# Expert weights in fourteen places, five expert groups made four, and the last expert gathering its own tokens

### What is the reference?

```python
def _moe(h, router, w1, w3, w2):            # h: 256 x 1024; 8 experts, inner width 3584
    ...
    top_v, top_i = lax.top_k(logits, TOP_K)  # TOP_K = 2
    top_w = jax.nn.softmax(top_v, axis=-1)
    ...
    for e in range(N_EXPERTS):
        y = y + gates[:, e:e + 1] * _swiglu(hf, w1[e], w3[e], w2[e])
    return y.reshape(b, t, d)

def second_block(x, ...):
    ...
        h = rms_norm(x, norm_mix[l])
        qa, ka, va, u, qm, km, vm, gates = split_in(h @ w_in[l])
        ...
        ys = s5_ssm(u, ...)   # h_t = a h_(t-1) + b u_t, complex; uses powers of a's phase
```

### What does the change do?

The number of places goes from 12 to 14, in the loop too; two of them are the context halves of X and H. The GpSimd table, which lay there, is now begun when four of the last fourteen halves have been used, by two copies on VectorE, and its scratch lies where places 2 and 3 are. The 64-token expert joins the group of the 96-token one before it. The last expert's tokens are gathered at the start of its own pass, and the group before it is flushed and scattered there too, before its first half instead of behind its second; no gather for a following pass is made any more. Some semaphores are merged to make room for two new ones.

```diff
-PLACES = 12
+PLACES = 14
+CTX_PLACES = (0, 1)
+REGION_PLACES = {2: 23808, 3: 21760, 4: 25856, 11: 17664, 12: 19712}
+RING_PLACES = {2: 2, 3: 0, 4: 1}
+TABLE_PLACES = 4
...
-          Group(5, (MIDDLE,), (2, 3), (0, 1), (4, 5), (6, 7), (0, 1, 4, 5), (2, 3), (2, 2), 2),
-          one(6, LOW, (0,), (2,), (4,), (6,), put_parts=2))
-LAST = one(7, MIDDLE, (0, 1), (2, 3), (4, 5), (6, 7))
+          Group(5, (MIDDLE, LOW), (2, 3, 6), (0, 1, 7), (4, 5, 4), (6, 7, 2), (0, 1, 4, 5), (2, 3, 4), (2, 3, 2), 3))
+LAST = one(7, MIDDLE, (0, 1), (2, 3), (4, 5), (6, 7), put_parts=3)
...
-LOOP_PLACES = [(STATIC_HALVES + j) % PLACES for j in range(7)]
+LOOP_PLACES = [(STATIC_HALVES + j) % PLACES for j in range(PLACES)]
...
         def half_place(p):
 
-            if p in (1, 2, 0, 9, 10):
-                at = {0: 25856, 1: 23808, 2: 21760, 9: 17664, 10: 19712}[p]
-                return region[:, at:at + HALF]
+            if p in CTX_PLACES:
+                return (X, H)[p][:, 1, :, :].rearrange("p k t -> p (k t)")
+            if p in REGION_PLACES:
+                return region[:, REGION_PLACES[p]:REGION_PLACES[p] + HALF]
...
-            first_free = {1: (s_e_ready, 1), 2: (s_qr_ready, 2), 3: (s_q_ready, MLA_HEADS // 2), 5: (s_wo_ready, 4),
-                          7: (s_wo_ready, 8), 11: (s_htok_t, 4)}
+            first_free = {3: (s_qr_ready, 2), 5: (s_q_ready, MLA_HEADS // 2), 7: (s_wo_ready, 4),
+                          9: (s_wo_ready, 8), 13: (s_htok_t, 4)}
...
-                    if m >= 7:
-                        used = n - 7 + 1
-                    elif i:
-                        used = n - 7 + 1
-                    else:
-                        used = n - PLACES + 1
-                    half(e, m, LOOP_PLACES[m % 7], used)
+                    half(e, m, LOOP_PLACES[m % PLACES], n - PLACES + 1)
...
                 n = len(parts)
+                if grp is LAST:
+                    gather(g, grp)
+                    scatter(g, previous, grp.scatter)
                 pe.wait_ge(s_xg_ready, g + 1)
...
-                    if at == FLUSH_AT and previous:
+                    if at == FLUSH_AT and previous and grp is not LAST:
                         scatter(g, previous, grp.scatter)
...
-                    if at == grp.downs() + GATHER_AFTER:
+                    if at == grp.downs() + GATHER_AFTER and following:
...
-                    if at == FLUSH_AT and previous:
+                    if at == (0 if grp is LAST else FLUSH_AT) and previous:
                         flush_even(previous, hv)
+                    if at == 0 and grp is LAST:
+                        tokens(g, grp)
...
+            dve.wait_ge(s_half_used, n_loop * HALVES + (STATIC_HALVES - PLACES + TABLE_PLACES))
+            dve.tensor_copy(rot_re[:, :, 0], cos1)
+            dve.tensor_copy(rot_im[:, :, 0], sin1).then_inc(s_table_begun, 1)
...
-            pool.wait_ge(s_lat_ready, 6)
-
-            pool.tensor_copy(rot_re[:, :, 0], cos1)
-            pool.tensor_copy(rot_im[:, :, 0], sin1)
+            pool.wait_ge(s_x_updated, X_MIX1)
+            pool.memset(y_T, 0.0).then_inc(s_y_zero, 1)
+
+            pool.wait_ge(s_table_begun, 1)
             n = 1
```

More of the change, by code:

```diff
@@ L388, in build @@
         s_mixer_in = sem("mixer_in")
-        s_ssm_in = sem("ssm_in")
         s_ones_ready = sem("ones_ready")
-        s_gate_in = sem("gate_in")
+        s_gate_u_in = sem("gate_u_in")
         s_val_in = sem("val_in")
         s_v_in = sem("v_in")
-        s_u_in = sem("u_in")
         s_silu_zero = sem("silu_zero")
@@ L412, in build @@
         s_z_ready = sem("z_ready")
-        s_mh_hi = sem("mh_hi")
+        s_tile_hi = sem("tile_hi")
         s_weights_hi = sem("z_hi")
@@ L416, in build @@
         s_heads_in = sem("heads_in")
+        s_ssm_in = sem("ssm_in")
         s_values_hi = sem("bo_hi")
@@ L442, in build @@
         s_ffn_hi = sem("ffn_hi")
-        s_ffn_h_hi = sem("ffn_h_hi")
         s_ffn_lo = sem("ffn_lo")
@@ L485, in build @@
         s_place_in11 = sem("place_in11")
+        s_place_in12 = sem("place_in12")
+        s_place_in13 = sem("place_in13")
         s_half_used = sem("half_used")
@@ L507, in build @@
         s_ssm_expanded = sem("ssm_expanded")
+        s_table_begun = sem("table_begun")
         s_e_ready = sem("e_ready")
@@ L529, in build @@
         s_wout_ready = sem("wout_ready")
-        s_n_hi_ready = sem("n_hi_ready")
         s_n_lo_ready = sem("n_lo_ready")
@@ L540, in build @@
         place_in = [s_place_in0, s_place_in1, s_place_in2, s_place_in3, s_place_in4, s_place_in5, s_place_in6,
-                    s_place_in7, s_place_in8, s_place_in9, s_place_in10, s_place_in11]
+                    s_place_in7, s_place_in8, s_place_in9, s_place_in10, s_place_in11, s_place_in12, s_place_in13]
         psum = ctx.enter_context(nc.psum_tensor("psum", [P, 8, 512], F32))
@@ L572, in half_place @@
         def half_place(p):
-            if p in (1, 2, 0, 9, 10):
-                at = {0: 25856, 1: 23808, 2: 21760, 9: 17664, 10: 19712}[p]
-                return region[:, at:at + HALF]
+            if p in CTX_PLACES:
+                return (X, H)[p][:, 1, :, :].rearrange("p k t -> p (k t)")
+            if p in REGION_PLACES:
+                return region[:, REGION_PLACES[p]:REGION_PLACES[p] + HALF]
             if p == PLACES - 1:
                 return H[:, 0, :, :].rearrange("p k t -> p (k t)")
-            return ring[:, {3: 2, 5: 0, 7: 1}[p - (p + 1) % 2], HALF * ((p + 1) % 2):HALF * ((p + 1) % 2) + HALF]
+            return ring[:, RING_PLACES[(p - 1) // 2], HALF * ((p + 1) % 2):HALF * ((p + 1) % 2) + HALF]
         def ctx_half(t):
@@ L803, in _ @@
                     sp.wait_ge(s_norm_sum, 1)
-                    sp.dma_start(z_gate, cols(A["e_w_in"][0], 512, 512)).then_inc(s_gate_in, 16)
+                    sp.dma_start(z_gate, cols(A["e_w_in"][0], 512, 512)).then_inc(s_gate_u_in, 16)
                     sp.dma_start(z_val, cols(A["e_w_in"][0], 0, 512)).then_inc(s_val_in, 16)
@@ L812, in _ @@
                     sp.wait_ge(s_z_ready, 7)
-                    sp.dma_start(z_u, cols(A["e_w_in"][0], 1024, 512)).then_inc(s_u_in, 16)
+                    sp.dma_start(z_u, cols(A["e_w_in"][0], 1024, 512)).then_inc(s_gate_u_in, 16)
                 if n >= RING:
@@ L1440, in _ @@
                         lambda at: ((n0 + at) % PLACES, 16 * ((n0 + at) // PLACES + 1)),
-                        GROUPS[g - 1].put_parts if g else 0, (GROUPS + (LAST,))[g + 1])
+                        GROUPS[g - 1].put_parts if g else 0, (GROUPS + (None,))[g + 1])
             pe.wait_ge(s_items_ready, 2)
@@ L1446, in _ @@
                         i * HALVES + STATIC_HALVES,
-                        lambda m: (LOOP_PLACES[m % 7], i * (16 * HALVES // 7) + 16 * (STATIC_USES[LOOP_PLACES[m % 7]] + m // 7 + 1)),
-                        LAST.put_parts, LAST)
-            scatter(n_loop + len(GROUPS), LAST.put_parts, LAST.scatter)
+                        lambda m: (LOOP_PLACES[m % PLACES],
+                                   i * (16 * HALVES // PLACES) + 16 * (STATIC_USES[LOOP_PLACES[m % PLACES]] + m // PLACES + 1)),
+                        LAST.put_parts, None)
+            scatter(n_loop + len(GROUPS), len(LAST.parts()), LAST.scatter)
             norm(N_MIX2, sq_both, TAIL)
@@ L1738, in weights_hi @@
                 if i == 0:
-                    act.wait_ge((s_gate_in, s_val_in, s_v_in, s_u_in)[part], 16)
+                    act.wait_ge((s_gate_u_in, s_val_in, s_v_in, s_gate_u_in)[part], 32 if part == 3 else 16)
                 if m >= 2:
@@ L1749, in _ @@
                                        scale=gain[:, 0, k, v:v + 1])
-                a.then_inc(s_mh_hi, 1)
+                a.then_inc(s_tile_hi, 1)
             weights_hi(1)
@@ L1820, in _ @@
                     a = act.activation(f_hi[:, s, k, :], H[:, s, k, :], ACT.Identity, bias=mod[:, 0, 24 + k, s:s + 1])
-                a.then_inc(s_ffn_h_hi, 1)
+                a.then_inc(s_tile_hi, 1)
             def ffn_silu(p, ps):
@@ L1974, in _ @@
                 experts(g, grp, before(events_of, g), before(crosses_of, g), before(halves_of, g),
-                        GROUPS[g - 1] if g else None, (GROUPS + (LAST,))[g + 1])
+                        GROUPS[g - 1] if g else None, (GROUPS + (None,))[g + 1])
             act.wait_ge(s_items_ready, 2)
@@ L1979, in _ @@
                 experts(i + len(GROUPS), LAST, i * events_of(LAST) + before(events_of), i * crosses_of(LAST) + before(crosses_of),
-                        i * HALVES + STATIC_HALVES, LAST, LAST)
+                        i * HALVES + STATIC_HALVES, GROUPS[-1], None)
             flush_even(LAST, n_loop * HALVES + STATIC_HALVES)
@@ L2103, in _ @@
                 act.wait_ge(s_h_ready, h_before(N_FFN2) + k + 1)
-                act.activation(n_hi[:, k, :], H[:, 0, k, :], ACT.Copy).then_inc(s_n_hi_ready, 1)
+                act.activation(n_hi[:, k, :], H[:, 0, k, :], ACT.Copy).then_inc(s_tile_hi, 1)
             def relu(p, ps):
```

(13 more changed lines are left out.)

### What did one profiled run look like?

One profiled execution on the slowest core, in us unless ns is written; L12 is line 12 of the kernel. 1 busy time (PEld: TensorE's weight loads), 2 busy tenths in 40 slices (PEclk: granted clock), 3 DMA queues, 4 the chain that ended last, 5 costly groups with the idle time before them and its releaser, 6 DMA issues.

```text
span 2243.6 us, 35685 instructions
## 1 busy us (share of the span) xinstructions
PE 2121.5 (95%) x15122; PEld 1318.8 (59%) x15122; DVE 849.0 (38%) x1592; ACT 538.7 (24%) x988; POOL 57.7 (3%) x93
## 2 busy tenths in 40 slices
PE   5998899999999989998899999999999999999997
PEld 2566688888854663432333343343333877798997
DVE  4798533334533342032002200201122366665554
ACT  4124422224432420010000000000011133533453
POOL 0000000000005000000000000000002100000000
PEclk9999999999999989999899999999999999999999
DMA  9884232322212359999999999999996323245541
GB/s 384 335 347 177 75 113 79 109 101 79 79 39 93 118 202 380 353 385 401 419 412 391 384 399 392 383 360 398 413 394 237 127 92 105 83 151 187 178 168 48
DMA packets 160308, 536.71 MB, mean 239 GB/s; under 512 B 7072, under 2 KB 31776, under 8 KB 139168
## 3 DMA queue, kind: packets, MB, share of 16 engines
q1 hardware_dynamic: 160016, 534.08, 62.8%
q0 software_dynamic: 144, 0.52, 0.1%
HBM read 533.53 MB, written 1.05 MB: 238 GB/s over the span
## 4 chain that ended last, share of the span: by engine, by line
PE 82%; DMA 7%; DVE 7%; DVEq 2%; ACT 1%; issue 1%; SPq 0%; ACTq 0%
PE psum L1384 15%; PE psum L960 11%; PE psum L967 10%; PE psum L968 10%; PE psum L969 10%; PE psum L1388 7%; PE psum L1409 6%; DMA ring<-in_o_exp_w 4%; PE psum L1413 3%; DVE region L2288 2%; PE psum L984 2%; DVEq L2291 1%; DMA region<-in_o_exp_w 1%; PE psum L1317 1%; PE psum L1486 1%
## 5 line engine op out<-in xcount | busy, mean ns | idle before, releaser
L967 PE MATMUL psum<-region_r 128*128 128x512 f32 (+1 forms) x1360 | 471.1, 346 | 31.7 <-DVE region_r L2380 8.8
L968 PE MATMUL psum<-region_r 128*128 128x512 f32 (+1 forms) x1264 | 427.8, 338 | 0.0
L969 PE MATMUL psum<-region_r 128*128 128x512 f32 (+1 forms) x1136 | 390.4, 344 | 0.0
L967 PEld LDWEIGHTS psum<-region_r 128*128 128x128 f32 x1360 | 260.9, 192 | 76.5 <-issue 38.7
L968 PEld LDWEIGHTS psum<-region_r 128*128 128x128 f32 x1264 | 242.6, 192 | 24.7
L969 PEld LDWEIGHTS psum<-region_r 128*128 128x128 f32 x1136 | 217.8, 192 | 25.5
L1384 PE MATMUL psum<-ring,region 128*32 128x512 f32 (+1 forms) x1792 | 182.6, 540 | 3.2 <-DMA ring<-in_o_exp_w 3.2
L1384 PE MATMUL psum<-region 128*32 128x512 f32 (+1 forms) x1520 | 153.3, 535 | 2.4 <-DMA region<-in_o_exp_w 1.4
L960 PE MATMUL psum<-H,ring 128*128 128x256 f32 x576 | 128.7, 380 | 0.0
L1384 PEld LDWEIGHTS psum<-ring,region 128*32 128x32 f32 x1792 | 56.6, 110 | 111.3 <-issue 96.5
L960 PEld LDWEIGHTS psum<-H,ring 128*128 128x128 f32 x576 | 108.4, 190 | 16.4 <-ACT region L2000 1.3
(11 more groups left out here) (374 smaller groups left out, 2576.8 us busy)
## 6 DMA issues: line engine op xcount, KB each, us to landing
ring<-in_o_exp_w SPq DMA_DIRECT2D x165, 1024.0 KB, 10.8
region<-in_o_exp_w SPq DMA_DIRECT2D x141, 1024.0 KB, 10.2
ring<-in_w_ada SPq DMA_DIRECT2D x24, 2048.0 KB, 10.5
ring<-in_w_ff SPq DMA_DIRECT2D x16, 2048.0 KB, 8.1
H<-in_o_exp_w SPq DMA_DIRECT2D x30, 1024.0 KB, 10.6
ring<-in_e_ffn_w SPq DMA_DIRECT2D x22, 1024.0 KB, 7.9
ring<-in_w_in SPq DMA_DIRECT2D x10, 2048.0 KB, 8.0
region<-in_e_w_in SPq DMA_DIRECT2D x4, 2048.0 KB, 15.9
```

The source lines that it names most:

```text
L967: pe.matmul(out, a_hi, b_hi, start=first, stop=False)
L968: pe.matmul(out, a_hi, b_lo, start=False, stop=False)
L969: mm = pe.matmul(out, a_lo, b_hi, start=False, stop=last)
```

### How long did it take before?

| | before |
|---|---|
| median of 3 runs | 2244.66 us (2243.21 to 2249.42) |
| the profiled execution, its own time | 2245.41 us |
| its span | 2243.6 us, mean granted clock 0.978 |
| PE busy | 2121.5 us (95%) |
| DVE / ACT / POOL busy | 849.0 / 538.7 / 57.7 us |
| DMA over the span | 536.71 MB, 239 GB/s |
| loads of expert weights | 336, each 1024 KB (1.05 MB) |
| DMA in the slices of about 56 us between 842 and 1683 us | 360 to 419 GB/s |

### What did the forecast say?

The expert stretch was taken to swing between TensorE and the DMA queue as limits. Places -5, merge -12, last expert +5 and no cost for the table sum to -12 us: 2233 us, between 2222 and 2243.

### What happened to the run time?

The kernel now needs 0.5% less time.

| | before | after |
|---|---|---|
| median | 2244.4 us (6 runs, 2243.21 to 2249.42) | 2233.95 us (6 runs, 2232.63 to 2237.78) |
| ratio after/before, 95% interval | | 0.995 (0.9938 to 0.9962) |
| the profiled execution, its own time | 2245.41 us | 2232.99 us |
| its span | 2243.6 us | 2231.2 us |
| PE busy | 2121.5 us | 2110.7 us |

The kernel is 10.5 us faster. The same changed kernel, measured a second time, with 10 runs and a kernel before of its own beside it, took 2239.53 us beside 2246.22 us before, ratio 0.9969 (0.9954 to 0.9985), 6.7 us faster.

The account below looks back on a forecast made before the run.

Parts of the forecast that it names:

- The table ends about 5 us behind the experts and costs nothing: GpSimd's 36 us table, begun some ten weights before the end, finishes about 5 us behind the experts; later work has slack: no cost.
- Two more places save 5 us at the first hand-over from a TensorE-bound to a queue-bound group: At the hand-over at 946 us two more weights are waiting, saving 2 x 2.6 = 5 us.
- The merged stretch takes 203 us instead of 214.6: Group 5 and expert 6, 214.6 us together, take 203 us once merged: 12 us saved.
- TensorE's share: Merged stretch: 125.7 us less the 3.8 us gather, plus two thirds of (119.4 - 3.8) for the 64-token expert, about 199 us.
- The queue's share: Merged stretch: 83.1 MB less about two weights fetched earlier, so 81 MB at 403 GB/s = 201 us.
- The 2 us added for both being near the limit: Merged stretch: with TensorE at about 199 us and the queue at 201 us, both near 200, 203 us is expected.
- The last expert loses 5 us: Last pass: about 2 us for scattering three parts and some 3 us waiting for the hand-over, 5 us lost.
- The 2 us for a third scatter part: Last expert: it scatters three parts instead of two, about 2 us lost.
- the 3 us of hand-over: Last expert: it waits some 3 us for the hand-over from the group before.
- the 3.8 us saved on the gather for nobody: Last expert: its own gather ahead of its first weight is offset by dropping one made for nobody, 3.8 us each way.
- The way to slower that was named: TensorE waits between merged experts, last gather, flush and scatter expose 12 us, late table adds more: about 2254 us; slower 0.09.

### Why the prediction came out, and which of its steps were wrong

The forecast was 2233 us, 12 us less than before, and 2233.95 us was measured. The sum was right because misses of both signs cancelled, and part of the agreement is luck: the experts gained 16.7 us where 12 were forecast, the stretch behind them lost 9.2 us where nothing was, and a second measurement of the same kernel gave only 6.7 us.

**The main cause of the gain.** The stretch of the experts became 16.7 us shorter (894.3 to 877.6 us, 877.2 to 877.7 us in four traces of kernels with the same experts), because TensorE and the load queue now work near their limits at the same time in the merged stretch (TensorE busy for 197.85 of 198.6 us, DMA at 410 GB/s). Three parts of the change did it:

- Grouping the 64-token expert with the 96-token one is worth 7.0 us with 12 places (887.2 instead of 894.3 us) and 7.0 us with 14 (877.6 instead of 884.6 us).
- The last expert gathering for itself is worth 3.2 us (324.9 to 321.7 us from the merged stretch on, with the merge and 12 places). It was not tried without the merge.
- Two more places are worth 6.4 us with the merge and the own gather in place: 3.2 us in the second group and 3.2 us in the merged stretch. The two traces differ by 9.1 us (886.7 to 877.6 us), but 2.7 us of that is the second group having been slower in the one trace than in others with 12 places. The places in the last expert's loop went from 7 to 14 as well, and that brought nothing: its pass took 124.9 us with either.

**What gave half of it back.** 9.2 us were lost behind the last weight: VectorE's six adds took 9.52 instead of 2.45 us, TensorE waited 7.3 us, and the norm's matmuls took 9.21 instead of 7.11 us, as the granted clock was 0.50 for about 4 us behind the wait. The cause is GpSimd's table, which now runs at the same time as the adds. With the table's multiplications on VectorE instead of GpSimd these were 2.46, 0.2 and 7.10 us and the kernel took 2227.9 us beside 2244.21 us for the kernel before; with only the last doubling on GpSimd left out (the upper half of the table is then missing) they were 2.46, 0.2 and 7.11 us and it was 8.4 us faster than the changed kernel beside it.

Point by point:

- *The table ends about 5 us behind the experts and costs nothing.* **This is the step that failed.** The table ended 9 us behind the last weight (1707.4 against 1698.4 us). The step looked only for who needs the table, and found slack. It did not look at who works beside GpSimd: VectorE has to make six adds, each reading two tensors from SBUF, exactly then. Cost 9.2 us instead of 0. The Trainium skill, "SBUF — State Buffer", section "Who interferes with whom", says that a VectorE instruction with two SBUF inputs contends with a GpSimd instruction that reads SBUF, and calls the hold on the port pair that the two engines share an exclusive lock. The trace agrees: four of the adds took 2.1 to 2.5 us each beside table instructions of 1.93 to 2.35 us, where an add takes 0.41 us alone. That it is the port and nothing else that the two share, no run here tells apart.
- *Two more places save 5 us at the first hand-over from a TensorE-bound to a queue-bound group.* Right in mechanism; measured 3.2 us there (202.5 to 199.3 us). The step counted the deeper queue again in the merged stretch, and it shows there too: 321.7 to 318.5 us from there on with all else in the experts equal.
- *The merged stretch takes 203 us instead of 214.6.* Measured 198.6 us, 16 us saved instead of 12. By steps it is 9.8 us for the merge alone, 2.9 us for the last expert's gather moved out, and 3.2 us for the places. TensorE's share was forecast as 199 us, and PE was busy for 197.85 us. The queue's share was forecast as 201 us at 403 GB/s, and it moved 410 GB/s. The 2 us added for both being near the limit did not appear.
- *The last expert loses 5 us.* It lost 1.8 us (122.4 to 124.2 us, both up to the last matmul). The 2 us for a third scatter part are that (3.7 us for two parts, 5.4 us for three); the 3 us of hand-over are not there: the timeline of PE in the changed kernel has gather, scatter and first weight back to back:

```profile
1574.20 3.81 PE L958 MATMUL psum<-region 128*128 128x96 f32 x32
1577.94 1.13 PE L1315 MATMUL psum<-region,rstd 64*128 64x256 f32 x8
...
1582.79 0.60 PE L1315 MATMUL psum<-region 64*128 64x256 f32 x4
1583.32 1.92 PE L1385 MATMUL psum<-X,region 128*32 128x512 f32 x16
```

  Within the pass the 3.8 us for its own gather and the 3.8 us saved on the gather for nobody did cancel, as forecast. The 3.2 us that gathering for itself brings arise in the merged stretch (2.9 us of them), where TensorE has no slack and has one gather less to make.
- *Not in the forecast:* the third group became 0.8 us longer (235.2 to 236.0 us), as its gather for the group behind it, now of 160 tokens, took 4.61 instead of 3.81 us.
- *Chance.* By these stretches the change is worth 16.7 - 9.2 = 7.5 us. The first comparison showed 10.5 us, the second 6.7 us. The start of the experts, which no part of the change moves, lay at 821.6 us in one execution of the changed kernel and at 826.1 us in another, with a granted clock of 1.00 and 0.88 between 180 and 220 us. The kernel before stood at 826.6 us in its one trace. Four of the eight traces of this case began early and four late, too few to say how often either occurs. Behind the norm chance has a hand too: from the end of its matmuls to the end of the span six traces took 511.2 to 511.9 us and two took 514.2 and 515.3 us, with the same work there.

The way to slower that was named had the late table in it, as "adds some more", without a mechanism. Had the merge brought nothing, the table would have been enough to undo the gain: with the merge undone and the rest of the change kept the kernel took 2242.4 us beside 2244.21 us before.

### What carries over to other kernels?

When work moves in time, check two things: who waits for its result, and which engine will now run beside it. In this kernel a GpSimd job with SBUF inputs reached into a stretch where VectorE's two-input adds were on the critical path, and each add that met it took about as long as one GpSimd instruction. Ending the job a few microseconds earlier, or giving it to a VectorE that is idle ahead of the join (the multiplications took 20.6 us there against 34.3 us on GpSimd), removed all of the wait.

Where some stages are held by compute and others by the load queue, put their work side by side until both limits are level; from then on a small piece on TensorE that used to hide has its price: taking a gather of 3.8 us out of the merged stretch brought 2.9 us there. And a sum that comes out right is not evidence for its terms: read each stretch from the trace.

### What did the runs show of the hardware?

- VectorE and GpSimd took turns instruction by instruction while both worked on tensors in SBUF: four adds of 0.41 us became 2.1 to 2.5 us each, about the length of the neighbour's instruction (1.93 to 2.35 us). The eight adds after them, with one input in PSUM, took 3.23 us in all, as before, but they ran when the table had ended, so whether they would have been held is open.
- TensorE's granted clock was 1.00 up to the last scatter. After the wait of 7.3 us it was 0.50 from 1710 to 1714 us and 1.00 from 1716 us, and the norm's matmuls took 9.21 us against 7.11 us at a clock of 1.00: 2.1 us on top of the wait itself, each time (9.25 us in the second trace of the changed kernel, 9.11 us in that without the merge).
- The same code can run at a different granted clock in the same place from one execution to the next: 1.00 and 0.88 between 180 and 220 us in two traces of the changed kernel, which then began the experts 4.5 us apart. The Trainium skill, "TensorE: Matmul & The Clock Gate", section "What's actually happening", says that one kernel measures different numbers of matmuls at the low clock from run to run. The two traces agree with that. A difference of 5 us between two single traces of this kernel is therefore worth nothing until it is found inside the stretch that was changed.
